# A new opening for an eight-core attention layer: gain row spread by a matmul, dummy matmuls, a first tile in halves, another load order

**Profile.** The page is one execution under the profiler, slowest core; times in us unless marked ns, Lnnn a source line. Parts: engine busy times, 40 slices in busy tenths (PEclk is TensorE's granted clock), DMA queues, the critical chain, the costliest instruction groups (busy, mean ns, idle before and its releaser), DMA issues.

```text
span 330.6 us, 4802 instructions; the slowest of 8 cores (326.2 to 330.6 us)
## 1 busy us (share of the span) xinstructions
PE 304.6 (92%) x1809; PEld 267.5 (81%) x1809; DVE 232.9 (70%) x420; ACT 205.5 (62%) x345; POOL 24.0 (7%) x29
## 2 busy tenths in 40 slices
PE   0498999999999999999999999999999999996792
PEld 0398988889988888888998998889999898785581
DVE  0597952758888867989767776777545548995973
ACT  1778665734554576776745476788564558969322
POOL 1060000000000010000000100000000000036230
PEclk9999999999999999999999999999999999997898
DMA  6798661121120510315221542306235048888401
GB/s 159 282 273 270 191 214 43 63 65 63 58 70 0 179 47 15 127 64 189 66 65 63 164 154 67 128 0 193 63 127 192 0 129 241 269 255 281 163 0 63
DMA packets 16406, 41.83 MB, mean 127 GB/s; under 512 B 1632, under 2 KB 7808, under 8 KB 16256
## 3 DMA queue, kind: packets, MB, share of 16 engines
q1 hardware_dynamic: 14976, 37.23, 34.8%
q0 software_dynamic: 1264, 3.78, 3.7%
q10 hardware_dynamic: 144, 0.52, 0.7%
HBM read 41.00 MB, written 0.52 MB: 126 GB/s over the span
## 4 chain that ended last, share of the span: by engine, by line
PE 80%; DVE 10%; DMA 5%; ACT 3%; issue 2%; SPq 0%; ACTq 0%; DVEq 0%
PE ps L518 20%; PE ps L519 19%; PE ps L520 19%; PE ps L719 6%; PE ps L690 5%; DMA xt<-in_x 5%; PE ps L673 3%; PE ps L672 3%; DVE wl L938 3%; DVE xl L938 1%; PE ps L629 1%; DVE pt L1118 1%; PE ps L530 1%; DVE xn L1047 1%; DVE prob L1093 1%
## 5 line engine op out<-in xcount | busy, mean ns | idle before, releaser
L518 PE MATMUL ps<-wh,xh 128*128 128x256 f32 (+1 forms) x224 | 71.8, 321 | 1.4 <-issue 0.7
L519 PE MATMUL ps<-wl,xh 128*128 128x256 f32 (+1 forms) x224 | 69.6, 311 | 0.0
L520 PE MATMUL ps<-wh,xl 128*128 128x256 f32 (+1 forms) x224 | 69.6, 311 | 0.0
L938 DVE TENSOR_TENSOR wl<-raw,wh 128x1024 fp32r<-128x1024 f32 x47 | 58.9, 1266 | 6.2 <-ACT wh L773 5.9
L773 ACT ACTIVATE wh<-raw 128x1024 fp32r<-128x1024 f32 x48 | 49.6, 1054 | 19.1 <-PE ps L520 17.9
L518 PE MATMUL ps<-xh,wh 128*128 128x512 f32 (+2 forms) x136 | 52.2, 384 | 0.0
L520 PE MATMUL ps<-xh,wl 128*128 128x512 f32 (+2 forms) x136 | 51.4, 378 | 0.0
L519 PE MATMUL ps<-xl,wh 128*128 128x512 f32 (+2 forms) x136 | 51.3, 377 | 0.0
L518 PEld LDWEIGHTS ps<-wh,xh 128*128 128x128 f32 x224 | 43.0, 192 | 4.6 <-issue 0.9
L520 PEld LDWEIGHTS ps<-wh,xl 128*128 128x128 f32 x224 | 42.9, 192 | 2.3
L519 PEld LDWEIGHTS ps<-wl,xh 128*128 128x128 f32 x224 | 43.0, 192 | 1.8
(11 more groups left out here) (192 smaller groups left out, 481.1 us busy)
## 6 DMA issues: line engine op xcount, KB each, us to landing
raw<-in_w_chunks SPq DMA_DIRECT2D x50, 512.0 KB, 3.9
xt<-in_x SPq DMA_DIRECT2D x8, 512.0 KB, 7.8
over_h<-in_w_chunks SPq DMA_DIRECT2D x6, 512.0 KB, 6.1
over_l<-in_w_chunks SPq DMA_DIRECT2D x6, 512.0 KB, 6.8
w<-in_w POOLq DMA_DIRECT2D x1, 1024.0 KB, 6.6
norm_gb<-in_norm_g ACTq DMA_DIRECT2D x1, 512.0 KB, 8.3
table<-in_tab_slc POOLq DMA_DIRECT2D x1, 512.0 KB, 8.6
table<-in_tab_dil POOLq DMA_DIRECT2D x1, 512.0 KB, 5.2
```

Source lines behind the costliest of these rows:

```text
L518: nc.tensor.matmul(dst, lh, rh, start=first, stop=False, skip_group_check=True)
L519: nc.tensor.matmul(dst, lh, rl, start=False, stop=False, skip_group_check=True)
L520: return nc.tensor.matmul(dst, ll, rh, start=False, stop=last, skip_group_check=True)
L938: nc.vector.tensor_tensor(low, given, high.bitcast(f32), ALU.subtract).then_inc(s_wl, 1)
```

**Timings so far.**

| | before |
|---|---|
| measured, median of 3 | 332.88 us (332.75 to 333.41) |
| the profiled execution's span, slowest core | 330.6 us (cores 326.2 to 330.6) |
| TensorE busy | 304.6 us, 92% |
| VectorE busy | 232.9 us, 70% |
| ScalarE busy | 205.5 us, 62% |
| chain that ended last: TensorE / VectorE / DMA | 80% / 10% / 5% |

**Reference program.**

```python
def rmsnorm(x, g):
    y = x * lax.rsqrt(jnp.mean(x * x, axis=-1, keepdims=True) + RMS_EPS)
    return y * g

xn = rmsnorm(h, norm_g)                        # 1024 tokens x 1024
proj = einsum('bsd,dc->bsc', xn, w_in)         # queries, keys, values, gates
o_nsa = compressed + selected + window attention (gated) * silu(z_n)
o_dil = dilated attention * silu(z_d)
merged = sigmoid(mg0) * (o_nsa @ w_br_nsa) + sigmoid(mg1) * (o_dil @ w_br_dil)
out = rmsnorm(h + merged @ w_out, final_g)
```

**Modification.** The row norm_g (4 KB) goes into one partition of `table`; two matmuls with a row of ones spread it over the partitions, and ScalarE copies it to norm_gb ahead of its first word. The identity goes out on ScalarE's queue. TensorE does seven matmuls on ones at the start, the spread between the third and the fourth. The first tile is normed, turned and cut in two halves with semaphores of their own. The loads have a list of their own, with a weight chunk first, and ORDER is rearranged up to S2.

```diff
 ORDER = """
-SQ0 NM0 SQ1 NM1 Wh Wl XT0 SQ2 NM2 XT1 VN7:0 Wh SQ3 Wl SQ4 NM3 NM4 XT2 VN3:0 VN3:1 SQ5 VN7:1 E Wh E NM5 XT3 Wh XT4
-    VN4:0 VN4:1 GW VN5:0 E SQ6 VN5:1 Wl Wl NM6 E XT5 Q0:0 Wh SQ7 Wl NM7 XT6 VN6:0 VN6:1 E Wh Wl XT7 Q0:1 Wh Wl E
-    Kslc.0:0 Kslc.0:1 Kslc.1:0 E QT0 Kslc.1:1 QE0 VT:0 E VT:1 Wh Wh Wl
-S0 E VTT Ck.0:0 Wl X0 N0 VTE Ck.0:1 T0
-S1 Ck.1:0 Wh L0 X1 Ck.1:1 N1 T1 E Wl
-S2 PV0 Kwin.0:0 X2 L1 Kwin.0:1 N2 PV1 E Wh Wh E
+Wh SQ0 NM0 SQ1 Wl Wh NM1 XT0 NM2 SQ2 XT1 Wl SQ3 VN7:0 SQ4 NM3 XT2 VN3:0 VN3:1 Wh E NM4 Wl XT3 E VN7:1 XT4 NM5 GW Wh SQ5 E VN4:0
+    VN5:0 VN5:1 NM6 SQ6 Wl E VN4:1 XT5 Wh Q0:0 VN6:0 NM7 SQ7 Wl XT6 Wh Wl E XT7 Wl VN6:1 Wh Q0:1 Kslc.0:0 E Kslc.0:1 QE0 QT0 Kslc.1:0
+    Kslc.1:1 E VT:0 E Wl VT:1 Wh
+S0 VTT E Ck.0:0 Wh X0 Ck.0:1 N0 Wh VTE T0
+S1 X1 Wl Ck.1:0 L0 N1 Ck.1:1 T1 E
+S2 PV0 X2 L1 Kwin.0:0 Wl Kwin.0:1 N2 PV1 E Wh Wh E
...
+LOADS = "w0 x0 x1 w1 x2 x3 x4 w2 x5 w3 x6 x7 w4".split()
+WARM, WARM_BEFORE_G = 7, 3
...
-                for n, t in enumerate(TILE_ORDER):
+                for word in LOADS:
+                    n = int(word[1:])
+                    if word[0] == "w":
+                        load_chunk(n)
+                        continue
                     if n >= 3:
                         sp.wait_ge(s_xn, n - 2)
-                    sp.dma_start(xt[n % 3][:, :], x_v[t]).then_inc(s_x[n % 3], 16)
-                    if n in (1, 3, 4, 5):
-                        load_chunk((1, 3, 4, 5).index(n))
+                    sp.dma_start(xt[n % 3][:, :], x_v[TILE_ORDER[n]]).then_inc(s_x[n % 3], 16)
...
-                pool.dma_start(ident[:, :], ident_in).then_inc(s_ident, 16)
...
+                pe.wait_ge(s_warm, 2)
+                for n in range(WARM):
+                    nc.tensor.matmul(ps[:, 2, :], mix_nsa[:, 0, 0:P], mix_nsa[:, 1, :], start=True, stop=True)
+                    if n == WARM_BEFORE_G - 1:
+                        pe.wait_ge(s_g, 16)
+                        for b in range(2):
+                            spread = nc.tensor.matmul(ps[:, b, :], mix_nsa[0:1, 0, 0:P], table[0:1, b * HALF:(b + 1) * HALF], start=True, stop=True)
+                        spread.then_inc(s_spread, 1)
...
-                act.dma_start(norm_gb[:, :], norm_g.partition_broadcast(P)).then_inc(s_const, 16)
+                act.dma_start(table[0:1, :], norm_g.rearrange("(o d) -> o d", o=1)).then_inc(s_g, 16)
+                act.dma_start(ident[:, :], ident_in).then_inc(s_ident, 16)
...
+                act.wait_ge(s_spread, 1)
+                nc.scalar.activation(norm_gb[:, :], ps[:, 0:2, :].rearrange("p b c -> p (b c)"), ACT.Copy).then_inc(s_const, 1)
...
-                    nc.vector.scalar_tensor_tensor(xn[n % 2][:, :], xt[n % 3][:, :], stat[:, 2, n:n + 1], norm_gb[:, :],
-                                                   ALU.mult, ALU.mult).then_inc(s_xn, 1)
+                    for c0, c1, done in ((0, HALF, s_xn_half), (HALF, D, s_xn)) if n == 0 else ((0, D, s_xn),):
+                        nc.vector.scalar_tensor_tensor(xn[n % 2][:, c0:c1], xt[n % 3][:, c0:c1], stat[:, 2, n:n + 1], norm_gb[:, c0:c1],
+                                                       ALU.mult, ALU.mult).then_inc(done, 1)
+                nc.vector.memset(mix_nsa[:, :, :], 1.0).then_inc(s_warm, 1)
...
```

More of the change, by code:

```diff
@@ L149 @@
 S22 Wh Wh T21 PV20 BRnsa.0:0 Wl X22 BRnsa.0:1 L21 Wh N22 PV21 E Wl O21
-S23 Wh Wh T22 MG2:0 Wl X23 Wl MG3:0 Wh N23 L22 Wl Wh PV22 Wl Wh T23 MG2:1 Wl Wh Wh PV23 E L23 Wl Wh MG3:1 Wl O23 Wh Wl
-    ZT1 Wh BRnsa.1:0 E G1 BRnsa.1:1 Wl BRdil.0:0 Wh E BRdil.0:1 BRdil.1:0 E Wh Wh BRdil.1:1 Wl MT0 E Wh Wh ME0 MT1 Wl
-    WO.0:0 Wl ME1 Wh Wh Wh Wl WO.1:0 Wh Wl Wl WO.0:1 WO.1:1 E E
+S23 Wh Wh T22 MG2:0 Wl X23 Wl MG3:0 Wh N23 L22 Wl Wh PV22 Wl Wh T23 MG2:1 Wl Wh Wh PV23 E L23 Wl Wh MG3:1 Wl O23 Wh Wl ZT1 Wh
+    BRnsa.1:0 E G1 BRnsa.1:1 Wl BRdil.0:0 Wh E BRdil.0:1 BRdil.1:0 E Wh Wh BRdil.1:1 Wl MT0 E Wh Wh ME0 MT1 Wl WO.0:0 Wl ME1 Wh
+    Wh Wh Wl WO.1:0 Wh Wl Wl WO.0:1 WO.1:1 E E
 """
 WORDS = ORDER.split()
+LOADS = "w0 x0 x1 w1 x2 x3 x4 w2 x5 w3 x6 x7 w4".split()
 STEPS = [(UNIT_NAMES[word[:-2]], int(word[-1])) for word in WORDS if ":" in word]
@@ L347, in program @@
         fstat = sbuf("fstat", [P, 6])
-        s_const, s_ident, s_gpos, s_tab, s_aug, s_w1, s_w2 = (sem(n) for n in ("s_const", "s_ident", "s_gpos", "s_tab", "s_aug", "s_w1", "s_w2"))
+        s_g, s_spread, s_table, s_const, s_ident, s_gpos, s_tab, s_aug, s_w1, s_w2 = (sem(n) for n in ("s_g", "s_spread", "s_table", "s_const", "s_ident", "s_gpos", "s_tab", "s_aug", "s_w1", "s_w2"))
         s_aug1, s_slope, s_tail = sem("s_aug1"), sem("s_slope"), sem("s_tail")
@@ L363, in program @@
             sem(n) for n in ("s_foldh", "s_fold", "s_oh", "s_other", "s_o", "s_zt", "s_og", "s_ogh", "s_ogl"))
+        s_xn_half, s_turn_half, s_xh_half, s_xl_half = (sem(n) for n in ("s_xn_half", "s_turn_half", "s_xh_half", "s_xl_half"))
         s_vtt, s_vth, s_vtl, s_warm, s_zt_in, s_merged, s_mt, s_mh, s_ml = (sem(n) for n in ("s_vtt", "s_vth", "s_vtl", "s_warm", "s_zt_in", "s_merged", "s_mt", "s_mh", "s_ml"))
@@ L459, in load_chunk @@
                     sp.dma_start(loaded(c), w_chunks[c].rearrange("p (i c) -> p i c", c=QUARTER)).then_inc(s_raw[RAW[c]], 16)
-                for n, t in enumerate(TILE_ORDER):
+                for word in LOADS:
[3 more added lines that the diff above has]
+                        continue
                     if n >= 3:
                         sp.wait_ge(s_xn, n - 2)
-                    sp.dma_start(xt[n % 3][:, :], x_v[t]).then_inc(s_x[n % 3], 16)
-                    if n in (1, 3, 4, 5):
-                        load_chunk((1, 3, 4, 5).index(n))
-                for c in range(RING, len(CHUNKS)):
+                    sp.dma_start(xt[n % 3][:, :], x_v[TILE_ORDER[n]]).then_inc(s_x[n % 3], 16)
+                for c in range(sum(word[0] == "w" for word in LOADS), len(CHUNKS)):
                     load_chunk(c)
@@ L525, in turn_tile @@
                         pe.wait_ge(s_ident, 16)
-                    pe.wait_ge(s_xn, n + 1)
+                    if n == 0:
+                        pe.wait_ge(s_xn_half, 1)
+                    else:
+                        pe.wait_ge(s_xn, n + 1)
                     if n >= 2:
@@ L529, in turn_tile @@
                     for k in range(KT):
+                        if n == 0 and k == KT // 2:
+                            last.then_inc(s_turn_half, 1)
+                            pe.wait_ge(s_xn, 1)
                         last = nc.tensor.transpose(ps[:, 2 + 2 * (n % 2) + k // 4, (k % 4) * P:(k % 4 + 1) * P],
@@ L583, in dense @@
                         t = u[1]
-                        if part == 0:
+                        if t == OWN and part == 0:
+                            pe.wait_ge(s_xl_half, 1)
+                        else:
                             pe.wait_ge(s_xl, TILE_ORDER.index(t) + 1)
@@ L851, in square_sum @@
                     nc.scalar.activation(stat[:, 1, n:n + 1], stat[:, 0, n:n + 1], ACT.Sqrt, scale=1.0 / D, bias=eps[:, :]).then_inc(s_rt, 1)
-                act.dma_start(norm_gb[:, :], norm_g.partition_broadcast(P)).then_inc(s_const, 16)
+                act.dma_start(table[0:1, :], norm_g.rearrange("(o d) -> o d", o=1)).then_inc(s_g, 16)
+                act.dma_start(ident[:, :], ident_in).then_inc(s_ident, 16)
                 act.wait_ge(s_warm, 1)
-                nc.scalar.activation(fstat[:, 5:6], eps[:, :], ACT.Sqrt).then_inc(s_warm, 1)
+                nc.scalar.activation(fstat[:, 5:6], eps[:, :], ACT.Sqrt).then_inc(s_table, 1)
+                act.wait_ge(s_spread, 1)
+                nc.scalar.activation(norm_gb[:, :], ps[:, 0:2, :].rearrange("p b c -> p (b c)"), ACT.Copy).then_inc(s_const, 1)
                 for step in SCHEDULE:
@@ L864, in _ @@
                         t, bank = TILE_ORDER[n], 2 + 2 * (n % 2)
+                        if n == 0:
+                            act.wait_ge(s_turn_half, 1)
+                            nc.scalar.activation(xh[:, 0:4, t * P:(t + 1) * P], ps[:, 2, :].rearrange("p (k t) -> p k t", t=P), ACT.Copy).then_inc(s_xh_half, 1)
+                            act.wait_ge(s_turn, 1)
+                            nc.scalar.activation(xh[:, 4:8, t * P:(t + 1) * P], ps[:, 3, :].rearrange("p (k t) -> p k t", t=P), ACT.Copy).then_inc(s_xh, 1)
+                            continue
                         act.wait_ge(s_turn, n + 1)
@@ L1043, in normed @@
                     if n == 0:
-                        dve.wait_ge(s_const, 16)
+                        dve.wait_ge(s_const, 1)
                     if n >= 2:
                         dve.wait_ge(s_turn, n - 1)
-                    nc.vector.scalar_tensor_tensor(xn[n % 2][:, :], xt[n % 3][:, :], stat[:, 2, n:n + 1], norm_gb[:, :],
-                                                   ALU.mult, ALU.mult).then_inc(s_xn, 1)
+                    for c0, c1, done in ((0, HALF, s_xn_half), (HALF, D, s_xn)) if n == 0 else ((0, D, s_xn),):
```

(9 more changed lines are left out.)

**Estimate beforehand.** Behind the opening TensorE, 92% busy, was taken to set the time. An earlier first product (2.3 us) plus a faster clock (0.7 us), with no net change of stalls, gave 332.9 - 3.0 = 329.9 us, range 328.0 to 332.0.

**After the run.** Slower: a run takes 1.4% more time than it did.

| | before | after |
|---|---|---|
| measured, median of 4 | 332.81 us | 337.14 us (336.56 to 337.32) |
| ratio to before | | 1.0136, interval 1.0116 to 1.0156 |
| the profiled execution's span, slowest core | 330.6 us | 334.6 us (cores 330.7 to 334.6) |
| TensorE busy | 304.6 us | 314.8 us |

What follows compares the result with a forecast made beforehand.

Steps and rivals of the forecast that it cites:

- The spread and its copy should be done by then. NM0 then keeps its place: Opening: gain spread and copied by the first tile's landing, left at 8.15 us, so the first tile's norm keeps its place.
- one weight cut on the way to the first product: Opening: ScalarE's and VectorE's orders still put the second tile's norm and one weight cut ahead of the first xl.
- The first product 2.3 us earlier: End of the opening: VN7's first product at about 14.7 us in place of 17.00, a gain of 2.3 us.
- the first tile's differences in halves: Opening: the xl of the first tile's first half takes about 0.6 us where the whole took 1.22.
- The dummy matmuls bring the clock up: 0.7 us: Start of TensorE's work: dummy matmuls raise the clock sooner, so VN7's first part gains about 0.7 us.
- No net change of the waits behind: Stage behind the opening: some small TensorE stalls, such as 1.15 us for a token tile, go and others come; net zero.
- The stated way to the other side: Opening: slow f32 matmuls start the first squares 3 to 4 us later, about 333.8 us; slower by over 0.2%: chance 0.06.

**Why the prediction was wrong.**

The change made the kernel slower, 337.14 us against 332.81 (ratio 1.0136), where 329.9 us was forecast. The main cause is the new order of the words behind the opening: with the old order put back, and nothing else, the ratio was 1.0046, so the order costs 3.0 us. (Each such difference is uncertain by about 1 us.) The new order puts the low cut of the fourth weight chunk behind a token tile's norm, and the eviction of a finished bank of keys behind the copies of the queries, and TensorE waits 0.85 and 0.94 us for them on every core. With the dummy matmuls out, where the order costs 3.3 us, moving just those two words took the ratio from 1.0084 to 1.0008, or 2.5 us. With the dummies in place the two words were not moved alone; there the old order also brought the first product forward by 1.3 us, since the new one puts a weight cut ahead of the first tile's squares. The second cause is the dummy matmuls: without any of the seven the ratio was 1.0084 with the new order, 1.7 us less, and 0.9984 with the old order, where they had cost 2.1 us. What costs in them is the three ahead of the spread, as far as the runs tell: with all seven in place and only ScalarE's copy moved behind the first tile's squares, the ratio was 1.0075. With both causes undone, no loss is left.

- **"The spread and its copy should be done by then. NM0 then keeps its place"** (the gain row is on all partitions before the first token tile lands, so that the first tile's norm is not delayed). This step failed. The three f32 matmuls of 512 columns took 5.49 us on the slowest core, the spread ran from 7.45 to 9.66 us, and ScalarE, which executes in order, had idled 6.52 us when it took the copy at 9.69. The first tile's squares started at 11.55 us in place of 8.15; 0.94 us of that is a weight cut that the new order puts ahead of them. (The prediction counted one weight cut on the way to the first product; on ScalarE there are two.) The spread alone, put into the kernel before, cost nothing (333.02 us, ratio 0.9992), since its matmuls there began at about 3 us. Order on the engine, not the operation, made it expensive. The Trainium skill, page "PSUM — Partial Sum Buffer", section "Engine vs sequencer instructions", says that ScalarE's and VectorE's queues are strict first in, first out. The traces agree: on the same core ScalarE started the weight cut at 6.74 us and the squares at 9.33 us when only its copy was moved behind the squares, and at 10.61 and 11.55 us with the copy ahead of them.
- **The first product 2.3 us earlier.** It came 1.1 us later on the slowest core (18.10 against 17.00 us), and 1.7 us later as a mean over the cores (17.87 against 16.19). With the dummies out it came 0.7 us earlier than before (15.49), and with the old order as well 1.3 us earlier (14.87). Of the forecast 2.3 us only 0.6 us, the first tile's differences in halves, had a row behind it. Of the 1.3 us that came, 0.7 us came with the spread alone in the kernel before (15.49), so about 0.6 us is left for the halves, the list of loads and the identity's queue. And little of it reaches the end: with both causes undone the ratio was 0.9984 (0.9968 to 1.0000), about 0.5 us, and with the spread alone 0.9992. An earlier first product is not handed through in full: with only ScalarE's copy moved, it came 2.1 us earlier than in the kernel after, but the first turn of a softmax row only 1.0 us, and on four cores TensorE waited 1.7 to 2.8 us for a later tile's norm.
- **The dummy matmuls bring the clock up: 0.7 us.** This failed too. On the slowest core the clock was up by the fourth dummy matmul but down again at the first product: there a matmul of 256 columns took 0.41 us, and only from about 22 us on 0.28; the granted clock in the window from 17.0 to 24.3 us was 0.77. The same column reads 1.00 for the kernel before, but there too matmuls took 0.41 us, up to 18.2 us on its slowest core. The Trainium skill, page "TensorE: Matmul & The Clock Gate", section "HAM oscillation — how this bites in real kernels", tells the same pattern: TensorE idles for its inputs and then starts cold again. The trace agrees in that TensorE executed only 1.23 us of transposes between the end of the dummies at 13.28 us and the next transposes at 17.25. With the dummies and the old order TensorE idled 0.74 us ahead of the second tile's transposes in place of 1.87, and the clock was still up at the first product on all eight cores. (In the kernel after it was so on one core.) The seven dummies cost 2.1 us there even so: what they gave in clock was less than what they took by their place.
- **No net change of the waits behind.** This step failed, was the dearest, and was dismissed in half a sentence. It rested on the idea that only late inputs make waits there, so that the words' new places need not be read. But two waits came from the places themselves, 0.85 + 0.94 = 1.8 us on every core, with the dummies and without. They are most of the 2.1 us that the kernel after loses between the first product and the first turn of a softmax row.
- **The stated way to the other side** named the slow f32 matmuls, ScalarE starting the squares 3 to 4 us later, and 333.8 us. The squares came 3.4 us later, so this mechanism was right, though 0.94 us of the 3.4 is the weight cut. Being slower got a chance of 6%. Its time was 3.3 us too low, about what the order cost, which it left out.

**What to carry to other kernels.**

When a change rewrites the order of work on in-order engines, read each moved item against its consumer: whatever now stands ahead of it, and what that in turn waits for, delays it, and two misplaced words here cost 2.5 us, more than the 0.5 us that the whole opening gained with both causes undone. A warm-up is work on the critical path as soon as anything needed is queued behind it. Price it against that: here it cost 2.1 us even where it kept the clock up. A warm-up placed wholly behind the spread was not run.

**What the runs showed of the hardware that was not expected.**

Dummy matmuls at the start of the kernel after, core 5: the weight loads of successive records are 0.85 us apart in the first group and 0.43 us apart in the last, a factor of two between the clock's two levels (1.2 and 2.4 GHz).

```profile
3.90 0.34 PEld L549 LDWEIGHTS ps<-mix_nsa 128*128 128x128 f32 x1 [0.52 <-issue]
4.75 0.34 PEld L549 LDWEIGHTS ps<-mix_nsa 128*128 128x128 f32 x1 [0.52 <-issue]
...
10.97 0.19 PEld L549 LDWEIGHTS ps<-mix_nsa 128*128 128x128 f32 x1 [0.24 <-issue]
11.40 0.19 PEld L549 LDWEIGHTS ps<-mix_nsa 128*128 128x128 f32 x1 [0.24 <-issue]
```

One plain f32 matmul of 512 columns, two records, thus costs 1.7 us at the low level. The clock column reads 1.00 over this stretch all the same, and in the kernel before from 17.0 to 24.3 us as well, although matmuls there took 0.41 us up to 18.2 us on core 2. So at the start of a trace the durations, not that column, tell the level.

Here a load of 4 KB on ScalarE's queue did not wait for the 512 KB loads issued around it: the row, issued at 0.74 us, let the spread start between 2.25 and 3.95 us on all cores of the kernels without dummy matmuls.
